# Rotary embeddings: the half swap by partition-shifted ScalarE copies in place of a TensorE permutation

**Profile.** One profiled execution on the slowest core, in us unless ns is written; L12 is line 12 of the kernel. 1 busy time (PEld: TensorE's weight loads), 2 busy tenths in 40 slices (PEclk: granted clock), 3 DMA queues, 4 the chain that ended last, 5 costly groups with the idle time before them and its releaser, 6 DMA issues.

```text
span 3324.5 us, 57535 instructions
## 1 busy us (share of the span) xinstructions
PE 3208.9 (97%) x21222; PEld 2868.7 (86%) x21222; DVE 2210.9 (67%) x2849; ACT 1494.1 (45%) x2001; POOL 119.3 (4%) x143
## 2 busy tenths in 40 slices
PE   7999999999999998999999999799999999999998
PEld 7898889887878887999889997699997989888876
DVE  5876888665766665454675458999865555677765
ACT  6443433454434445444343333656534533455553
POOL 0000000000000000000000000344100000000000
PEclk9999999999999999999999999899999999999999
DMA  6865777446767774555785568344455466644435
GB/s 221 280 241 196 269 283 251 167 157 221 278 236 269 269 255 163 183 182 181 267 305 183 182 223 315 112 150 145 140 177 183 151 228 249 227 146 146 146 125 179
DMA packets 191445, 688.42 MB, mean 207 GB/s; under 512 B 21904, under 2 KB 26256, under 8 KB 189968
## 3 DMA queue, kind: packets, MB, share of 16 engines
q1 hardware_dynamic: 183744, 669.07, 58.5%
q10 hardware_dynamic: 7504, 16.56, 1.4%
HBM read 683.45 MB, written 2.10 MB: 206 GB/s over the span
## 4 chain that ended last, share of the span: by engine, by line
PE 84%; DVE 11%; ACT 2%; DMA 2%; issue 1%; ACTq 0%; DVEq 0%; SPq 0%
PE psum L672 43%; PE psum L655 33%; DVE ring_parts L1874 3%; PE psum L715 1%; DVE work L2097 1%; DMA ring<-in_stream 1%; DVE arena_high L2102 1%; PE psum L818 1%; PE psum L750 1%; PE psum L682 1%; DVE arena_high L2103 1%; PE psum L702 1%; PE psum L742 1%; PE psum L724 1%; DVE work L2059 1%
## 5 line engine op out<-in xcount | busy, mean ns | idle before, releaser
L1874 DVE TENSOR_TENSOR ring_parts<-ring,hi_parts 128x1024 fp32r<-128x1024 f32 x1002 | 1186.5, 1221 | 386.6 <-ACT hi_parts L1116 376.4
L1116 ACT ACTIVATE hi_parts<-ring 128x1024 fp32r<-128x1024 f32 x1002 | 1024.7, 1056 | 668.4 <-DMA ring<-in_stream 653.5
L655 PE MATMUL psum<-arena_low_parts,hi_parts 128*128 128x256 f32 x6048 | 1122.5, 286 | 1.9 <-DVE ring_parts L1874 1.9
L655 PEld LDWEIGHTS psum<-arena_low_parts,hi_parts 128*128 128x128 f32 x6048 | 956.6, 193 | 14.1 <-issue 9.9
L655 PE MATMUL psum<-arena_low_parts,ring_parts 128*128 128x256 f32 x3088 | 879.0, 285 | 0.0
L672 PE MATMUL psum<-hi_parts,arena_high_parts 128*128 128x512 f32 x2304 | 759.2, 395 | 7.8 <-DVE ring_parts L1874 7.8
L672 PE MATMUL psum<-hi_parts,arena_low_parts 128*128 128x512 f32 x2112 | 696.5, 396 | 12.6 <-DVE ring_parts L1874 5.5
L655 PEld LDWEIGHTS psum<-arena_low_parts,ring_parts 128*128 128x128 f32 x3088 | 597.3, 193 | 0.0
L672 PEld LDWEIGHTS psum<-hi_parts,arena_high_parts 128*128 128x128 f32 x2304 | 434.4, 189 | 100.9 <-DVE ring_parts L1874 9.0
L672 PEld LDWEIGHTS psum<-hi_parts,arena_low_parts 128*128 128x128 f32 x2112 | 401.8, 190 | 99.4 <-issue 8.4
L672 PE MATMUL psum<-ring_parts,arena_low_parts 128*128 128x512 f32 x1216 | 477.6, 393 | 0.0
(11 more groups left out here) (325 smaller groups left out, 2257.4 us busy)
## 6 DMA issues: line engine op xcount, KB each, us to landing
ring<-in_stream SPq DMA_DIRECT2D x1272, 512.0 KB, 3.9
arena_high<-in_mem ACTq DMA_DIRECT2D x2, 1024.0 KB, 5.8
arena_high<-in_x ACTq DMA_DIRECT2D x1, 2048.0 KB, 11.9
arena_low<-in_x ACTq DMA_DIRECT2D x1, 2048.0 KB, 7.7
arena_high<-in_ssm_bc ACTq DMA_DIRECT2D x64, 32.0 KB, 2.4
arena_high<-in_ssm_bc ACTq DMA_DIRECT2D x16, 128.0 KB, 3.2
out<-arena_low SPq DMA_DIRECT2D x4, 512.0 KB, 3.6
arena_high<-in_decay ACTq DMA_DIRECT2D x1, 1024.0 KB, 8.5
```

The lines of the kernel that those rows point to most:

```text
L655: mm = pe.matmul(bank[:, half:half + S], r32(w[:, slot, cols]), r32(x[part][:, k, :]), start=(k == 0 and n == 0), stop=(k == KT - 1 and n ...
L1116: act.activation(r32(hi[:, g % RING, cols]), ring[:, g % RING, cols], ACT.Copy).then_inc(hi_made, 1)
L1874: dve.tensor_tensor(r32(slot), slot, as32(hi[:, g % RING, cols]), ALU.subtract).then_inc(cut_done, 1)
```

**Timings so far.**

| what | value |
|---|---|
| time, median of 3 runs (lowest, highest) | 3320.24 us (3313.39, 3321.2) |
| profiled execution: its time, its span | 3326.32 us, 3324.5 us |
| TensorE (PE) busy | 3208.9 us, 97% |
| VectorE (DVE) busy | 2210.9 us, 67% |
| ScalarE (ACT) busy | 1494.1 us, 45% |
| GpSimd (POOL) busy | 119.3 us, 4% |
| chain that ended last, by engine | PE 84%, DVE 11%, ACT 2%, DMA 2%, issue 1% |
| mean granted TensorE clock, of full | 0.978 |

**Computes.**

```python
def rope(x, pos):
    ...
    x1, x2 = xf[..., : d // 2], xf[..., d // 2:]
    return jnp.concatenate([x1 * cos - x2 * sin, x2 * cos + x1 * sin], axis=-1).astype(x.dtype)
...
i_q, i_k = rope(i_q), rope(i_k)
r_q, r_k = rope(r_q), rope(r_k)      # the attention branch's queries and keys likewise
```

**Change tried.** The permutation matmul is gone, and the rotary steps no longer use a side bank of PSUM. After the copy of the bank, ScalarE copies each half head of the bank into the partitions of the other half (`TMP[2]` in SBUF): two copies of 64 partitions for heads of 128, four of 32 partitions for heads of 64. The sign is put into the sine table, by the scale operand of its activation, which is -1 on the partitions of each first half. VectorE multiplies both SBUF tiles by their tables and adds them, once ScalarE has emptied the bank. ScalarE waits for the rotary step before (`roped`) before it writes `TMP[2]`.

```diff
-LOCAL = ("unit", "mod", "rms", "angles", "s5_params", "topk", "topk_end")
+LOCAL = ("unit", "mod", "rms", "angles", "s5_params", "topk", "topk_end", "rope")
...
# TensorE
-                elif kind == "rope":
-                    r = ROPE[step]
-                    bank = free_side(n)
-                    pe.wait_ge(*emptied(B0[step[1]] + step[2]))
-                    width = S if step[1] == "ik" else 2 * S
-                    pe.matmul(bank[:, 0:width], perms[:, 1 if step[1] in ("ik", "iq") else 0, :],
-                              work[:, TMP[r % 2], 0:width], start=True, stop=True).then_inc(side_done, 1)
...
# ScalarE
-                        did(act.activation(ropes[:, 2 * which + 1, :], rope_ang[which], ACT.Sin))
+                        did(act.activation(ropes[:, 2 * which + 1, :], rope_ang[which], ACT.Sin,
+                                           scale=turn_sign[:, which:which + 1]))
...
                     if r >= 2:
                         act.wait_ge(roped, r - 1)
-                    width = S if phase == "ik" else 2 * S
-                    b = B0[phase] + u // 2
-                    act.activation(work[:, TMP[r % 2], 0:width], stream_bank(b)[:, 0:width],
-                                   ACT.Copy).then_inc(evacuated[b % 4], 1)
+                    did(act.activation(work[:, TMP[r % 2], 0:width], stream_bank(b)[:, 0:width], ACT.Copy))
+                    if r:
+                        act.wait_ge(roped, r)
+                    half = 32 if phase in ("ik", "iq") else 64
+                    for at in range(0, P, half):
+                        other = at + half if at // half % 2 == 0 else at - half
+                        ins = act.activation(work[at:at + half, TMP[2], 0:width], stream_bank(b)[other:other + half, 0:width],
+                                             ACT.Copy)
+                        if at + half < P:
+                            did(ins)
+                    ins.then_inc(evacuated[b % 4], 1)
...
# VectorE, in a function of its own; the steps around it stay in their order
+                if r == 0:
+                    dve.wait_ge(rope_ready, 2)
+                dve.wait_ge(*emptied(B0[phase] + b))
+                did(dve.tensor_tensor(raw, raw, cos, ALU.mult))
+                did(dve.tensor_tensor(swapped, swapped, sin, ALU.mult))
+                did.wait()
-                    else:
-                        dve.wait_ge(roped, r)
-                    dve.wait_ge(*written(n))
-                    did(dve.tensor_tensor(raw, raw, cos, ALU.mult))
-                    dve.tensor_tensor(swapped, side_bank(n)[:, 0:heads * S].rearrange("p (h t) -> p h t", h=heads), sin,
-                                      ALU.mult).then_inc(done, 1)
-                    did.wait()
-                    dve.wait_ge(*read(n))
...
# GpSimd, at the start
+            did(pool.memset(turn_sign, 1.0))
+            did.wait()
+            for which, start, end in ((0, 0, 64), (1, 0, 32), (1, 64, 96)):
+                did(pool.memset(turn_sign[start:end, which:which + 1], -1.0))
+                did.wait()
+            pool.nop().then_inc(consts_made, 1)
```

More of the change, by code:

```diff
@@ L133 @@
 SSM_COLS = SSM_B + SSM_C
-CONSTS_MADE = 5
+CONSTS_MADE = 6
 LATE = 1533
@@ L392, in program @@
         s5 = sb("s5", [P, 5, S5_PAIRS])
-        biases = sb("biases", [P, 3])
+        biases = sb("biases", [P, 5])
+        turn_sign = biases[:, 3:5]
         half_pi, round_up, minus_half_pi = biases[:, 0:1], biases[:, 1:2], biases[:, 2:3]
@@ L1133, in unit @@
                     act.wait_ge(*multiplied(phase, u))
+                    width = S if phase == "ik" else 2 * S
+                    b = B0[phase] + u // 2
                     if r >= 2:
                         act.wait_ge(roped, r - 1)
-                    width = S if phase == "ik" else 2 * S
-                    b = B0[phase] + u // 2
-                    act.activation(work[:, TMP[r % 2], 0:width], stream_bank(b)[:, 0:width],
-                                   ACT.Copy).then_inc(evacuated[b % 4], 1)
+                    did(act.activation(work[:, TMP[r % 2], 0:width], stream_bank(b)[:, 0:width], ACT.Copy))
[9 more added lines that the diff above has]
+                    ins.then_inc(evacuated[b % 4], 1)
                 elif phase in N_DST and u % 4 == 3:
@@ L1587, in top_k, with rope @@
                     dve.wait_ge(sel_ready, 1)
+            def rope(step):
+                r = ROPE[step]
+                phase, b = step[1:]
+                w = 1 if phase in ("ik", "iq") else 0
+                heads = 1 if phase == "ik" else 2
+                raw, swapped = (work[:, TMP[k], 0:heads * S].rearrange("p (h t) -> p h t", h=heads) for k in (r % 2, 2))
+                cos, sin = (ropes[:, 2 * w + k, :].unsqueeze(1).broadcast_to([P, heads, S]) for k in range(2))
+                if r == 0:
[4 more added lines that the diff above has]
+                did.wait()
+                if phase == "ik":
+                    did(dve.tensor_tensor(ikT[0:64, 0, :], raw[0:64, 0, :], swapped[0:64, 0, :], ALU.add))
+                    dve.tensor_tensor(ikT[64:128, 1, :], raw[64:128, 0, :], swapped[64:128, 0, :],
+                                      ALU.add).then_inc(roped, 1)
+                else:
+                    dst = {"iq": iqT, "aq": aqT, "ak": akT, "rq": rqT, "rk": rkT}[phase]
+                    dve.tensor_tensor(dst[:, 2 * b:2 * b + 2, :], raw, swapped, ALU.add).then_inc(roped, 1)
             def local(step):
@@ L1594, in local @@
                     angles()
+                elif step[0] == "rope":
+                    rope(step)
                 elif step[0] == "s5_params":
```

**Predicted.** TensorE was taken to bound the stretch from 176 to 620 us. Saving 17.6 us of matmuls, with added copies hidden and 1 us given back, was to give 3303.5 us, range 3296 to 3315.

**Outcome.** Change in run time: -0.4%.

| | before | changed |
|---|---|---|
| time, median of 7 runs (lowest, highest), us | 3319.84 (3313.39, 3321.41) | 3305.33 (3301.44, 3308.91) |
| ratio to before, 95% interval | | 0.996 [0.995, 0.997] |
| profiled execution, span us | 3324.5 | 3303.2 |
| PE busy, us | 3208.9 | 3186.9 |
| DVE busy, us | 2210.9 | 2210.2 |

The kernel is 14.5 us faster (3319.84 - 3305.33). TensorE is busy 22.0 us less and ScalarE 30.6 us more. The two profiled spans differ by more, 21.3 us. The table's last row may hold part of that: time in which the engine was granted less than full speed weighs (1 - 0.978) x 3324.5 = 73.1 us before and (1 - 0.980) x 3303.2 = 66.1 us after. If all of it were lost time, 14.3 us would be left, as an estimate with the most that the clock can weigh.

The account below looks back on a forecast made before the run.

Parts of the forecast that it names:

- Price of the matmuls: TensorE, 176 to 620 us: a wide rotary matmul costs 0.86 us by gaps between units; all 21 removed cost 17.6 us.
- The busy time of the group: Wide permutation matmuls on TensorE: 21.8 us busy, overlapping their neighbours, so taken as an upper bound on the saving.
- ScalarE's copies hidden: ScalarE at rotary steps: 29.9 us of added copies, 0.6 to 2.4 us a step, should stay hidden in its waits.
- the 65.5 us of idle time: ScalarE's wait for TensorE ahead of the bank copies at rotary steps, taken as room for the added copies.
- a copy of fewer partitions takes as long: ScalarE's shifted copies: each taken to last as long as a 128x512 copy, 597 ns.
- VectorE's lost wait: VectorE at rotary steps: same four operations, loses its 25.5 us wait for the permutation, giving the cuts more room.
- The sum: Whole kernel: 17.6 us saved on TensorE, 1 us of it given back, 3303.5 us predicted.
- The 1 us: Part of the saving taken as given back where modulation units already make TensorE wait: 1 us.
- What would end on the other side: Longer bank emptying delays ScalarE's and VectorE's cuts; all 29.9 us on the chain gives 3332.5 us; slower by over 0.3%: 0.06.

**Why the prediction was right, and what its sum missed.**

**What caused the gain.** TensorE sets the pace of this kernel, and 21 small float32 matmuls left its instruction order. In the chain of the kernel before, a 512-column one is a piece of 0.86 us between two weight units; in the changed kernel that piece is missing and its neighbours keep their lengths. With the matmuls put back into the changed kernel, unread and waited for by nobody, it took 3324.3 us against 3321.3 us for the kernel before: the whole gain of 14.5 us was gone, though VectorE still had no permutation to wait for. With the kernel before cut to one column a matmul, all waits kept, it took 3307.0 us, 14.3 us less. With each matmul made four times it took 53.8 to 56.5 us more, 17.9 to 18.8 us a set.

**Price of the matmuls.** The prediction took 0.86 us from the difference of two gaps (1.73 us with a rotary step, 0.87 us without) and got 17.6 us for the 21. That held: the slope of the fourfold kernel is within 1.2 us of it. The busy time of the group, 21.8 us, was rightly taken as a bound only, since pipelined matmuls overlap in the records.

**ScalarE's copies hidden.** The prediction said that 29.9 us of added copies would stay in ScalarE's idle time. ScalarE's busy time rose by 30.6 us, and the kernel without the copies was only 0.9 us faster than the changed one on the same chip. This step held, to within what these times can tell, about 2 us. But the room was smaller than the 65.5 us of idle time suggested: the same copies made a second time cost 9.3 us, and TensorE's waits for cuts went from 3.6 to 13.0 us (a cut splits data for TensorE's products: ScalarE copies it rounded, then VectorE subtracts). Idle time summed over a stretch does not say how much fits ahead of one cut. The assumption that a copy of fewer partitions takes as long held as well: 592 ns for 64 and 588 ns for 32 partitions, 597 ns for 128. The Trainium skill, "ScalarE: Activation LUTs", section "What ACT_TABLE_LOAD costs", gives an ACTIVATE with immediate scale and bias on a tile of 128 partitions 186 ns plus 0.833 ns for each element of a lane. An estimate from that page for 512 elements is 612 ns, and the trace agrees within 4%, for 128, 64 and 32 partitions.

**VectorE's lost wait.** VectorE had waited 25.5 us for the permutation and now waits 0.4 us for ScalarE. The prediction expected that to give the cuts more room. It did not: VectorE's cuts waited 9.0 us longer for ScalarE's (20.2 to 29.2 us), and TensorE's wait for cuts rose from 1.7 to 3.4 us. Even with the shifted copies left out, so that ScalarE had no more to do than before, TensorE's wait for them was 2.2 us. The freed time was not used: VectorE's cuts were waiting for ScalarE's. This step failed in its direction, though it weighs under 2 us.

**The sum.** Predicted were 17.6 us saved and 1 us of it given back where units of modulation weights already made TensorE wait, 3303.5 us in all (its own terms give 3303.6); measured were 14.5 us, with an interval of 10 to 17 us by the ratio, and 3305.3 us. The 1 us had no row behind it. The runs show two terms in its place, in the stretch between the first and the last rotary copy, which holds 16.8 us of removed matmuls and shrank by 14.5 us. TensorE's waits rose by only 0.5 us: 1.9 us more for VectorE's cuts, but 1.4 us less, because the waits ahead of the permutations went with them, which the sum had left out. And TensorE spent 10.2 us at half clock where it had spent 6.8 us, 1.7 us by an estimate, a term that the sum did not have; what made the clock fall for longer is not shown. That leaves 0.1 us in the stretch, closer than one profile of each kernel can bear out. For the whole kernel the last microsecond or two can't be told from run to run changes: the profiled executions of the two kernels differ by 7 us in the weight of the time at the lower clock alone. So that the total came out 1.8 us from the forecast owes something to luck, while the cause and the price of the matmuls do not. What would end on the other side, all 29.9 us of copies on the chain, did not happen at this amount, but the doubled copies show the way it would have taken.

**What to carry to other kernels.**

On a kernel that one engine bounds, price a small step of that engine by the gap that it leaves in the chain, not by its busy time, and look for another engine's idle time to hold the work. Then check the place as well as the amount: the work must fit ahead of the next thing that the bounding engine needs from the receiving engine. Here 1.2 to 2.4 us a step fitted (two to four copies of 0.6 us), and twice as much cost 9.3 us over 21 steps.

**What the runs showed of the hardware.**

A one-column float32 matmul is not nearly free: 3.46 us for 16 of them (32 instructions), 0.216 us each, a quarter of the 0.86 us for 512 columns. The permutations cut to one column left gaps longer by the same 0.22 us. Shifting partitions on the way from PSUM to SBUF cost ScalarE nothing beyond a copy of its own: 588 to 597 ns whether 32, 64 or 128 partitions were moved, so four copies of a quarter of the partitions took 2.43 us, as long as four full ones.

TensorE's granted clock fell to half, 1.2 GHz, for short stretches in every profiled execution. In the changed kernel it was 0.50 of full from 412.2 to 419.0 us; it fell while one-column matmuls of a modulation step, which began at 409.4 us, were running. The same matmuls are no sufficient cause: in the kernel with the permutations cut to one column they began at 412.4 us, and the clock was 1.00 of full from 412 to 425 us. Over an execution the mean moved between 0.978 and 0.981 from kernel to kernel, which weighs up to 10 us here, as much as most of this change.
